# Level 64's exponentials straight from the running sum on ScalarE, and two hand-overs put ahead of weight splits

### Which function is being tuned?

```python
def hgrn2_mixer(q, f_logit, i, lb, gain):
    ...
    f = lb + (1.0 - lb) * jax.nn.sigmoid(z)
    k = (1.0 - lb) * jax.nn.sigmoid(-z)
    log_f = jnp.log(jnp.maximum(f, F_FLOOR))
    b = jnp.cumsum(log_f, axis=2)
    ...
    diff = b[:, :, :, None] - b[:, :, None, :]
    decay_ts = jnp.exp(jnp.where(causal, diff, NEG))
    scores = jnp.einsum('bnthd,bnshd,bntshd->bnhts', qf, k, decay_ts)
    ...
def reference(...):
    h = jnp.einsum('bsd,de->bse', x, w_in[l]) + b_in[l]
    qa, fa, ia, ub, qc, kc, vc, z = _split_columns(h)
    o_a = hgrn2_mixer(qa, fa, ia, lower_bounds[l], a_norm_gain[l])   # 4 heads, width 128
    o_b = pool_mixer(ub, pool_w[l], pool_scale[l])
    o_c = swa_sink_mixer(qc, kc, vc, attn_sinks[l])
    mix = jnp.concatenate([o_a, o_b, o_c], axis=-1) * jax.nn.silu(z)
    y = jnp.einsum('bse,ed->bsd', mix, w_out[l]) + b_out[l]
    x = layer_norm(ALPHA * x + y, ln_gain[l], ln_bias[l])
```

### What does the change do?

For level 64, VectorE no longer makes a difference tile. ScalarE reads the running sum itself and puts the value at the middle of the chunk in as the bias of the exponential: the lower half with scale -1 and the middle as it is, the upper half with its negative (`minus_mid`, made once for all heads in one small VectorE instruction). A bias is one column, so each of the two chunks needs its own pair: four exponentials of 64 columns in place of two of 128. Three rearrangements of the steps go with it: on ScalarE the taking of the CV projection stands ahead of `p_turn 0` and `split_high 18`, and the taking of the turned v ahead of `take Q 1` and `split_high 19`; on VectorE `use_sigmoid 1` stands ahead of `split_low 18` and `chunk_scores 0` ahead of `split_low 19`; and `mix_low 6` and `mix_low 7` stand ahead of `split_low 30`. TensorE's list is unchanged.

```diff
@@ act steps
-        take Q 0; logits 0; sigmoid 0; take G 0; split_high 17; sigmoid 1; logits 1; split_high 18; p_turn 0; take CV 0;
-        split_high 19; take Q 1; v_turn; sigmoid 2; p_turn 1; attend 0; attend 1; split_high 20; take B 1;
+        take Q 0; logits 0; sigmoid 0; take G 0; split_high 17; sigmoid 1; logits 1; take CV 0; p_turn 0; split_high 18;
+        v_turn; take Q 1; split_high 19; sigmoid 2; p_turn 1; attend 0; attend 1; split_high 20; take B 1;
@@ dve steps
-        query_products 0; split_low 17; normalise 1; split_low 18; split_low 19; start_sigmoid 2; use_sigmoid 1;
-        chunk_scores 0; use_sigmoid 2; query_products 1; mix 0; advance_state 0; split_low 20; windows 1; differences 2;
+        query_products 0; split_low 17; normalise 1; use_sigmoid 1; split_low 18; start_sigmoid 2; chunk_scores 0;
+        split_low 19; use_sigmoid 2; query_products 1; mix 0; advance_state 0; split_low 20; windows 1; differences 2;
...
-        use_sigmoid 11; scale 2; scale 3; mix 6; mix 7; split_low 29; split_low 30; mix_low 6; mix_low 7; split_low 31;
+        use_sigmoid 11; scale 2; scale 3; mix 6; mix 7; split_low 29; mix_low 6; mix_low 7; split_low 30; split_low 31;
@@ scalar: exponentials(h, part)
-                base = 5 * h
+                base = 4 * h
...
-                for n in () if part == 0 else (1, 2, 3):
+                for n in () if part == 0 else (1, 2):
...
+                if part == 1:
+                    act.wait_ge(sem["mid_ready"], 1)
+                    for c in range(OWN // CHUNK):
+                        at, mid = c * CHUNK, NEAR + c * CHUNK + CHUNK // 2
+                        nc.scalar.activation(hb["lv3"][:, at:at + CHUNK // 2], decay[:, h, mid - CHUNK // 2:mid], ACT.Exp,
+                                             bias=decay[:, h, mid - 1:mid], scale=-1.0)
+                        ins = nc.scalar.activation(hb["lv3"][:, at + CHUNK // 2:at + CHUNK], decay[:, h, mid:mid + CHUNK // 2], ACT.Exp,
+                                                   bias=minus_mid[:, h, c:c + 1])
+                    ins.then_inc(sem["exp_ready"], 1)
@@ vector: reach_flag(0)
+                    mids = decay[:, :, own].rearrange("d h (c t) -> d h c t", t=CHUNK)[:, :, :, CHUNK // 2 - 1]
+                    nc.vector.tensor_scalar(minus_mid[:], mids, -1.0, None, ALU.mult).then_inc(sem["mid_ready"], 1)
@@ vector: differences(h)
-                for n in (2, 3):
-                    lv = LEVELS[n]
-                    minus(hb[f"lv{n}"], decay[:, h, own], 2 * lv, lv - 1).then_inc(sem["diff_ready"], 1)
+                minus(hb["lv2"], decay[:, h, own], 2 * LEVELS[2], LEVELS[2] - 1).then_inc(sem["diff_ready"], 1)
```

More of the change, by code:

```diff
@@ L271, in trunk_kernel @@
             reach_max reach_turned reach_known values_taken near_done near_ready
-            d_ready sig_ready chain_used mixed_ready mix_high mix_ready diff_ready exp_ready prep_done
+            mid_ready d_ready sig_ready chain_used mixed_ready mix_high mix_ready diff_ready exp_ready prep_done
             scores_done score_step scores_taken chunk_done o_taken state_ready squares_split mean_done mean_taken inv_ready norm_done
@@ L325, in trunk_kernel @@
         near_log = sb("near_log", [P, A_HEADS])
+        minus_mid = sb("minus_mid", [P, A_HEADS, OWN // CHUNK])
         reach = sb("reach", [P, 1])
```

### What does the profiler show before the change?

One profiled execution on the slowest core, in us unless ns is written; L12 is line 12 of the kernel. 1 busy time (PEld: TensorE's weight loads), 2 busy tenths in 40 slices (PEclk: granted clock), 3 DMA queues, 4 the chain that ended last, 5 costly groups with the idle time before them and its releaser, 6 DMA issues.

```text
span 153.7 us, 2704 instructions; the slowest of 8 cores (152.7 to 153.7 us)
## 1 busy us (share of the span) xinstructions
PE 143.7 (93%) x945; PEld 128.6 (84%) x945; DVE 126.0 (82%) x306; ACT 101.0 (66%) x243; POOL 0.7 (0%) x5
## 2 busy tenths in 40 slices
PE   6989999999999999999999999999999999799920
PEld 2569999877778989999997999999999988588910
DVE  1366764699998558989999699889998899999982
ACT  3366723997854594697996669789996999320110
POOL 1000000000000000000000000000000000000000
PEclk9999999999999999999999999999999999999995
DMA  4999999885440301885339245796569723300044
GB/s 122 190 313 352 255 295 283 188 264 148 140 139 4 117 19 32 260 252 156 136 98 242 76 145 127 145 148 221 173 178 276 291 82 139 141 0 0 0 136 136
DMA packets 8834, 24.67 MB, mean 160 GB/s; under 512 B 1392, under 2 KB 2160, under 8 KB 8816
## 3 DMA queue, kind: packets, MB, share of 16 engines
q1 hardware_dynamic: 8672, 24.22, 55.0%
q10 hardware_dynamic: 144, 0.23, 0.5%
HBM read 23.40 MB, written 1.05 MB: 159 GB/s over the span
## 4 chain that ended last, share of the span: by engine, by line
PE 58%; ACT 19%; DVE 11%; DMA 4%; issue 4%; SPq 1%; DVEq 0%; ACTq 0%
PE bank L576 18%; PE bank L511 11%; PE bank L591 11%; PE bank L602 9%; ACT w_hi L839 5%; DMA prep<-w 4%; PE bank L556 4%; DVE w_lo L1068 3%; ACT prob L939 2%; ACT sig L876 2%; ACT sig L927 2%; ACT lin L875 2%; DVE landing L1196 1%; DVE mix_lo L1200 1%; ACT sig L929 1%
## 5 line engine op out<-in xcount | busy, mean ns | idle before, releaser
L576 PE MATMUL bank<-xt_hi,w_hi 128*128 128x256 f32 (+2 forms) x144 | 42.7, 297 | 0.0
L576 PE MATMUL bank<-xt_hi,w_lo 128*128 128x256 f32 (+2 forms) x144 | 41.2, 286 | 0.0
L576 PE MATMUL bank<-xt_lo,w_hi 128*128 128x256 f32 (+2 forms) x144 | 41.2, 286 | 0.0
L1068 DVE TENSOR_TENSOR w_lo<-raw,w_hi 128x1024 fp32r<-128x1024 f32 x27 | 32.9, 1220 | 5.6 <-ACT w_hi L839 5.2
L839 ACT ACTIVATE w_hi<-raw 128x1024 fp32r<-128x1024 f32 x27 | 28.5, 1056 | 11.0 <-DMA raw<-w 4.3
L576 PEld LDWEIGHTS bank<-xt_hi,w_hi 128*128 128x128 f32 x144 | 27.4, 190 | 0.5 <-issue 0.3
L576 PEld LDWEIGHTS bank<-xt_lo,w_hi 128*128 128x128 f32 x144 | 27.4, 191 | 0.1
L576 PEld LDWEIGHTS bank<-xt_hi,w_lo 128*128 128x128 f32 x144 | 27.4, 190 | 0.0
L591 PE MATMUL bank<-w_hi,xt_hi 128*96 128x512 f32 (+1 forms) x24 | 9.4, 392 | 0.0
L591 PE MATMUL bank<-w_lo,xt_hi 128*96 128x512 f32 (+1 forms) x24 | 9.4, 392 | 0.0
L591 PE MATMUL bank<-w_hi,xt_lo 128*96 128x512 f32 (+1 forms) x24 | 9.3, 389 | 0.0
(11 more groups left out here) (173 smaller groups left out, 317.2 us busy)
## 6 DMA issues: line engine op xcount, KB each, us to landing
raw<-w SPq DMA_DIRECT2D x31, 512.0 KB, 5.5
prep<-xr SPq DMA_DIRECT2D x2, 512.0 KB, 9.1
out<-prep SPq DMA_DIRECT2D x4, 256.0 KB, 2.4
landing<-xt SPq DMA_DIRECT2D x2, 448.0 KB, 10.2
raw<-w SPq DMA_DIRECT2D x3, 256.0 KB, 6.9
kc<-consts SPq DMA_DIRECT2D x1, 755.0 KB, 11.0
landing<-xt SPq DMA_DIRECT2D x3, 224.0 KB, 7.7
prep<-w SPq DMA_DIRECT2D x2, 256.0 KB, 9.5
```

The source lines that it names most:

```text
L576: mm = nc.tensor.matmul(o, wx[:, c], xx[:, kt, toks], start=(kt == 0 and step == 0), stop=(kt == KT - 1 and step == 2))
L1068: nc.vector.tensor_tensor(lo, raw[n % RAWS][:], hi.bitcast(F32), ALU.subtract).then_inc(sem["w_lo"], 1)
```

### What were the times without the change?

| | |
|---|---|
| time, median of 3 runs | 156.45 us (155.88 to 171.23) |
| profiled execution | 155.53 us, span 153.7 us |
| spans of the eight cores | 152.7 to 153.7 us |
| PE busy | 143.7 us, 93% of the span |
| DVE busy | 126.0 us, 82% |
| ACT busy | 101.0 us, 66% |
| 46 to 64 us: PE, DVE, ACT busy | 17.91, 13.89, 11.33 of 18 us |
| 64 to 82 us | 17.50, 17.03, 15.97 of 18 us |
| 82 to 98 us | 16.00, 14.53, 11.71 of 16 us |
| 98 to 115 us | 17.00, 15.24, 15.64 of 17 us |
| 115 to 133 us | 17.18, 16.68, 15.66 of 18 us |
| 133 to 147 us | 14.00, 13.44, 1.56 of 14 us |
| 147 to 154 us | 0.02, 3.85, 0.50 of 7 us |

### What did the forecast say?

TensorE was taken to bound the kernel, busy 143.7 of 153.7 us. 1.3 us won, less 0.1 us short at low parts 6 and 7 and 0.5 us given back, is 0.7 us: from about 156.3 to 155.6 us, range 154.7 to 156.7.

### Did it help?

Change in run time: +2.1%.

| | before | change |
|---|---|---|
| time, median | 156.16 us (154.98 to 171.23) | 159.09 us (158.57 to 159.21, 4 executions) |
| ratio, 95% interval | | 1.0207 (1.0140 to 1.0274) |
| profiled execution | 155.53 us, span 153.7 us | 158.99 us, span 157.2 us |
| spans of the eight cores | 152.7, 153.0, 153.0, 152.9, 153.5, 153.5, 153.7, 153.6 | 153.6, 154.1, 157.2, 154.4, 154.0, 154.3, 153.8, 154.4 |
| DVE busy, ACT busy | 126.0, 101.0 us | 124.9, 103.1 us |

The median is 2.9 us up, but only one core of the profiled execution is that much longer: core 2. The other seven have a median of 154.1 us, against 153.25 us for the eight of before. So there are two differences, one of about 3 us on one core and one of about 0.8 us on all. The other three executions of the change look the same, with the long core elsewhere: core 7 (157.4 us), cores 4 and 5 (156.8 and 156.6 us), core 7 (157.4 us).

What follows compares the result with a forecast made beforehand.

Steps and rivals of the forecast that it cites:

- The price of a biased exponential: ScalarE, level 64: four steps of 0.25 us (64 columns, bias) against two of 0.20 us, 0.6 us more a head.
- head 3's share: ScalarE's added work before 111 us passes through a low split and gates to mixed parts 6 and 7; 0.5 us given back.
- Head 0's share: ScalarE's 0.6 us more for head 0; the sum charged nothing for it, only some 0.5 us at the end.
- Head 1's share: ScalarE's 0.6 us more for head 1; the sum charged nothing for it, only some 0.5 us at the end.
- 1.3 us won: All of TensorE's standstill after its first products, the most that can be won, was counted as gain.
- The three waits: TensorE's standstills: 0.2 us for taken CV, 0.3 us for the turned v, 0.8 us for mixed low parts 6 and 7.
- The hand-overs for CV and the turned v: On ScalarE, taking both ahead of weight copies should remove TensorE's first 0.5 us of waits.
- the move ahead of one low split: VectorE makes mixed low parts 6 and 7 ready 1.2 us earlier, against 1.3 us wanted: 0.1 us short.
- The tail is not touched: The stretch behind TensorE's last product was taken to stay unchanged by the edit.

### Why was the prediction wrong?

The prediction was 155.6 us (154.7 to 156.7), a gain of 0.7 us. Measured were 159.09 us against 156.16 us.

**The main cause of the measured 2.9 us is a late first product on one core, about 3 us, and the same lateness is found in the kernel before.** In all four executions of the first measurement one or two of the eight cores ended at 156.6 to 157.4 us while the others ended at 152.6 to 154.6 us. In the profiled one that core began its first product at 8.76 us in place of 5.3 to 6.4 us, because the first transfers of w and x came late (ScalarE could begin to copy the first weights at 7.30 us, on the other cores at 3.5 to 5.3 us), ahead of anything that the diff touches. The kernel before with only an unused tile and semaphore added had such a core too (first product at 8.49 us). On two more chips 12 of 124 core executions at full clock of the kernel before and 8 of 78 of the change were 2 us late or more, 10% of both. On one of these chips the change ran in 155.69 us without a late core; of the executions there with all cores at full clock, one of five of the change and five of seven of the kernel before had a late core.

How the first measurement came to be so one-sided is not fully explained. If one core in ten is late whatever the kernel, a late one is in about half of the executions (1 - 0.9^8 is 0.57, if cores are independent). Then four of four has a chance of about one in ten. None in four executions of the kernel before (the three compared, 154.98 to 156.45 us, and the profiled one) has one of about 0.03, and both together one of about one in 300. That the change makes late cores somewhat more frequent is therefore not excluded; what is shown is that they come without it, and that it runs without them. What makes the first transfers of one core late was not tried.

**The change's own cost is 0.54 us, where 0.7 us of gain was forecast.** This is the time from a transposition of a single column, which TensorE makes at about 55 us just ahead of the keys of head 2, to VectorE's last take of the output (the last time it reads TensorE's results), 91.93 us on the eight cores after and 91.39 us on the eight before (medians, each within 0.11 us). The medians of the ends of the cores at full clock, which hold the start as well, differ by 0.6 to 0.85 us in three measurements (153.2 to 153.3 us before, 153.8 to 154.1 us after). On a chip at 0.96 of the clock the same stretch became 0.35 us shorter with the rearrangements alone, 1.17 us longer with the exponentials alone, and 0.56 us longer with both.

Step by step:

- *The price of a biased exponential: right.* The forecast was 0.25 us a step for 64 columns and 0.6 us more a head. The timeline of ScalarE, head 3, core 4, before and after:

```profile
109.90 0.30 ACT L976 ACTIVATE prep<-prep 128x128 f32<-128x128 f32 x1
110.10 0.26 ACT L986 ACTIVATE landing<-bank 128x128 f32<-128x128 f32 x1
...
114.29 1.04 ACT L839 ACTIVATE w_hi<-raw 128x1024 fp32r<-128x1024 f32 x1
```

```profile
110.26 0.34 ACT L982 ACTIVATE prep<-decay 128x64 f32<-128x64 f32 x1
110.50 0.34 ACT L984 ACTIVATE prep<-decay,minus_mid 128x64 f32<-128x64 f32 x1
110.74 0.34 ACT L982 ACTIVATE prep<-decay 128x64 f32<-128x64 f32 x1
110.98 0.34 ACT L984 ACTIVATE prep<-decay,minus_mid 128x64 f32<-128x64 f32 x1
111.22 0.26 ACT L996 ACTIVATE landing<-bank 128x128 f32<-128x128 f32 x1
...
115.41 1.04 ACT L840 ACTIVATE w_hi<-raw 128x1024 fp32r<-128x1024 f32 x1
```

  Four steps of 0.24 us stand where two of 0.20 us stood, 0.56 us more. A biased exponential of 64 columns lasts 0.34 us, longer than one of 128 columns without a bias (0.30 us). The Trainium skill, ScalarE: Activation LUTs, section What ACT_TABLE_LOAD costs, says that a bias read from a column adds about 93 ns to a fixed cost of 186 ns, with 0.833 ns for each column of the tile. The estimate by these figures is 333 ns for 64 columns with a bias and 293 ns for 128 without, and the rows (340 and 300 ns) agree.

- *Where head 3's share goes: the way was right, the end wrong.* The forecast sent it over ScalarE's list, a low split and the gates into a longer wait for mixed low parts 6 and 7. ScalarE's lag behind the kernel before rose from 0.57 to 1.12 us over head 3's exponentials, and VectorE came to the last gates 1.1 us later (128.75 in place of 127.64 us). But the wait for the parts did not grow. It was gone, and the share came out in VectorE's tail.

- *Head 0's share: missed.* The forecast put only head 3's 0.5 us on the path. But head 0's exponentials stand right ahead of a weight copy and the copy of the turned keys, whose bank TensorE needs again at once. Core 4 before and after:

```profile
54.81 0.47 ACT L919 ACTIVATE kn<-bank 128x384 f32<-128x384 f32 x1
55.06 0.27 PE L641 MATMUL bank<-kc,reach 128*1 128x128 f32 x1
55.43 0.50 PE L636 MATMUL bank<-kc,end_w 128*96 128x128 f32 x3
```

```profile
55.05 0.27 PE L642 MATMUL bank<-kc,reach 128*1 128x128 f32 x1
55.36 0.47 ACT L920 ACTIVATE kn<-bank 128x384 f32<-128x384 f32 x1
55.98 0.50 PE L637 MATMUL bank<-kc,end_w 128*96 128x128 f32 x3 [0.65 <-ACT kn L920]
```

  Before, the product began 0.15 us after the copy of the keys ended (55.28 us) and the trace listed no wait, though TensorE was already held up: with head 0's exponentials moved behind that copy the same product followed the single-column one after 0.11 us in place of 0.37 us. After the change, the copy and the product are both 0.55 us later, and TensorE is 0.55 us behind. Putting head 0's exponentials behind that copy only moved the wait: one of 0.52 us stood at the next transposition of the keys, and 0.14 us was won up to the near state (the products on the turned keys) and 0.08 us up to the last take. So that head 0's share is lost at the keys is shown, and how much of the end would come back without it was not measured.

- *Head 1's share: missed.* Over head 1's exponentials ScalarE's lag rose from 0.54 to 1.09 us. With the exponentials alone, on the chip at 0.96 of the clock, TensorE lost another 0.55 us between the near state and the second of the attention's output products (24.85 in place of 24.30 us), and with the rearrangements alone it won 0.29 us there (24.01 us). In the whole change the two cancel (24.34 us). Over head 2's exponentials ScalarE's lag rose from 0.56 to 1.12 us too, but there ScalarE then waited for TensorE, 0.42 us in place of 0.97 us, and was back at 0.57 us.

- *1.3 us won: not won.* The three waits did go, but new ones came: with the whole change 0.65 us at the keys, 0.4 us for the attention's bank and 0.2 us for a bank that ScalarE had still to take. TensorE's sum stayed at 1.3 us, and its last product began at 146.22 in place of 146.16 us. The hand-overs for CV and the turned v did bring TensorE back to 0.06 us behind (81.08 in place of 81.02 us), and the wait for the attention's bank then took this away again. Core 4 before and after:

```profile
83.30 0.66 PE L694 MATMUL bank<-pt,v_win 128*64 128x128 f32 x8
```

```profile
83.86 0.66 PE L695 MATMUL bank<-pt,v_win 128*64 128x128 f32 x8 [0.44 <-ACT landing L952]
```

  Mixed low parts 6 and 7 were made no earlier than before, as VectorE was 1.1 us late and the move ahead of one low split gives 1.1 us (low splits follow each other every 1.13 us; the forecast took 1.2 us):

```profile
131.37 0.76 DVE L1200 TENSOR_TENSOR mix_lo<-landing,mix_hi 128x256 fp32r<-128x256 f32 x2
```

```profile
131.34 0.75 DVE L1212 TENSOR_TENSOR mix_lo<-landing,mix_hi 128x256 fp32r<-128x256 f32 x2
```

  The wait for them went because TensorE was by then 1.0 us behind (126.83 in place of 125.84 us for the same product).

- *The tail is not touched: wrong.* Before, VectorE waited only 0.40 us for the last product, so it stood 0.40 us from setting the end itself. It came to the gates 1.1 us late, which is the sum of head 0's 0.55 and head 3's 0.56 us: the first ScalarE instruction after head 3's exponentials stands at 111.22 in place of 110.10 us. That used up the slack, and the last take was 0.5 us later (146.98 in place of 146.47 us) behind a TensorE that was on time. This is core 4's 0.5 us. An estimate from these rows: either share alone (0.55 or 0.56 us) would have left some 0.15 us after the slack.

- *The range* was made of one kernel's median and of the steps above, and put the late core at nothing, which added about 3 us to all four executions. This is the term that made the measured time miss it. Of the change's five executions with all cores at full clock on the last chip, it held three (155.69, 155.77 and 156.03 us); the others, 156.97 and 157.69 us, each had a core at 155.1 or 155.9 us.

### What carries over to other kernels?

A step that lengthens a busy engine's list is priced at every place where it stands, not at the one that ends the chain: look in the trace for hand-overs that follow within 0.2 us of their release (here 0.15 us), since they can take a delay in full though the waits view before the change does not list them. Before counting a gain of the bounding engine, read how long the engine of the tail waits for its last result, here 0.40 us: once that engine is later by more than this, it sets the end. And where one core of eight sets the time, look at the spans of all cores before explaining a ratio: a difference on one core, whole at its first instruction, is first tested against the unchanged kernel in enough executions. Small costs are better counted from a common instruction behind the start: with head 0's exponentials moved, the median end of the cores fell by 0.55 us, and the traces gave 0.08 us to the move.

### What did the runs show of the hardware that was not expected?

About one core execution in ten ends 2 us or more late, with the kernel before as with the change (12 of 124 and 8 of 78 at full clock). In the ten profiled executions six of the 80 cores began their first product at 8.3 to 8.8 us, two at 7.6 and 7.8 us, and all others at 5.2 to 7.0 us. The late core of the changed kernel's profile kept its delay to the end: from its single-column transposition on it took as long as the others. And the chips differed in the clock that they granted the same programs: 0.97 to 0.99 in the first measurement, 0.92 to 0.98 on most cores of the next chip, and 0.82 on some of the cores of the two others, often on two neighbouring cores while the rest had 0.98 to 0.99. At the lower clock the places where the engines wait differ too: TensorE's wait for the mixed low parts was 0.2 us in place of 0.8 with the order of before, and VectorE's 0.40 us before the last take was there with the change as well.
